# Shift and mask products of the prompt attention: 64-row tiles with the two heads beside each other

### What does this kernel compute?

```python
def masked_softmax(s, mask):
    s = jnp.where(mask, s.astype(jnp.float32), -jnp.inf)
    m = jnp.max(s, axis=-1, keepdims=True)
    ...
    e = jnp.exp(s - m)
    d = jnp.sum(e, axis=-1, keepdims=True)
    return e / jnp.where(d > 0, d, 1.0)
...
# compressed branch: 31 summaries of the keys, summary n ends at 16 n + 31
s = jnp.einsum('bqhd,bnd->bqhn', q, kc) * ATTN_SCALE
p = masked_softmax(s, (cmp_last[None, :] <= qpos[:, None])[None, :, None, :])
o_cmp = jnp.einsum('bqhn,bnd->bqhd', p.astype(q.dtype), vc)
...
# window branch; at 512 tokens it is causal attention, as are the selected and the block branch
s = jnp.einsum('bqhd,bkd->bqhk', q, k) * ATTN_SCALE
p = masked_softmax(s, mask[None, :, None, :])
return jnp.einsum('bqhk,bkd->bqhd', p.astype(q.dtype), v)
```

### Which lines change?

Shift and mask products contract over 64 rows in place of 128, head e in rows 64e to 64e + 63. `shift` now holds all 16 rows of branches and heads eight times over its partitions, written through a tile `XR`, and one `lset` takes the place of two. The causal mask becomes two products of 64 columns per head, the compressed mask of a column step one product of 512 columns per head in place of four of 128. The masks leave the constants and have a transfer of their own into space that other data use before, issued ahead of the first cached pages of the block attention; the first row step waits for it.

```diff
-C_ID, C_MASK, C_COVER, C_DELTA, C_HM, C_INVC, C_INVW, C_PICK, C_GSUM, C_HM4 = 0, 128, 318, 351, 359, 363, 395, 397, 413, 425
-NCONST = 429
+C_ID, C_COVER, C_DELTA, C_HM, C_INVC, C_INVW, C_PICK, C_GSUM, C_HM4 = 0, 128, 161, 169, 173, 205, 207, 223, 235
+NCONST = 239
+M_ID, M_ROW, M_COL, M_CMP = 0, HD, HD + 2 * P, HD + 4 * P
+NMASK = (M_CMP + T) // 2
...
+        XR = place("XR", [P, QT, P], F32, o_a + 16384 + 4096)
+        mask_words = place("mask_words", [P, NMASK], F32, o_vec + (V_PW + 146) * 4)
-        shift = place("shift", [P, 2, T], F32R, o_op + (KT + 2) * NT * 4 + 4096)
+        shift = place("shift", [P, T], F32R, o_op + (KT + 2) * NT * 4 + 4096)
...
# SyncE, load_lo
                     sp_.wait_ge(pool_mm, 2)
+                    sp_.dma_start(mask_words[:, :], a["masks"]).then_inc(masks_in, 16)
                     sp_.wait_ge(out_conv, 16 * 3)
                     load_unit(0)
                     load_unit(1)
...
# TensorE, row(n)
                     pe.wait_ge(vn_done, 1)
+                    pe.wait_ge(masks_in, 16)
...
-                            last = mm(psum[:, b + e, s * NCMP_P:(s + 1) * NCMP_P], masks[:, M_ID:M_ID + P],
-                                      masks[:, M_CMP + i * NCMP_P:M_CMP + (i + 1) * NCMP_P], start=False, stop=True, skip_group_check=True)
+                            half = slice(HD * e, HD * e + HD)
+                            last = mm(psum[:, b + e, s * NCMP_P:(s + 1) * NCMP_P], masks[half, M_CMP + i * P:M_CMP + (i + 1) * P],
+                                      masks[half, M_ID:M_ID + NCMP_P], start=False, stop=True, skip_group_check=True)
...
-                    for e in range(2):
-                        last = mm(psum[:, b + e, m - P:m], masks[:, M_ID:M_ID + P], masks[:, M_CAUS:M_CAUS + P],
-                                  start=False, stop=True, skip_group_check=True)
+                    for k in range(2):
+                        for e in range(2):
+                            half = slice(HD * e, HD * e + HD)
+                            last = mm(psum[:, b + e, m - P + HD * k:m - P + HD * k + HD], masks[half, M_ROW + k * P:M_ROW + (k + 1) * P],
+                                      masks[half, M_ID:M_ID + HD], start=False, stop=True, skip_group_check=True)
# TensorE, col(n)
-                    r = (0 if kind == "moba" else H * BRANCH[kind]) + 2 * t + e
-                    mm(out[e], pick[:, r:r + 1].to_broadcast([P, keys]), shift[:, int(kind == "moba"), lo:T],
-                       start=False, stop=False, skip_group_check=True)
-                for e in range(2):
-                    if kind == "cmp":
-                        for i in range(QT):
-                            last = mm(out[e][:, i * P:(i + 1) * P], masks[:, M_CMP + i * NCMP_P:M_CMP + (i + 1) * NCMP_P],
-                                      masks[:, M_ID:M_ID + P], start=False, stop=True, skip_group_check=True)
-                    else:
-                        last = mm(out[e][:, 0:P], masks[:, M_CAUS:M_CAUS + P], masks[:, M_ID:M_ID + P],
-                                  start=False, stop=True, skip_group_check=True)
+                    r = H * BRANCH[kind] + 2 * t + e
+                    half = slice(HD * e, HD * e + HD)
+                    mm(out[e], pick[half, r:r + 1].to_broadcast([HD, keys]), shift[half, lo:T], start=False, stop=False, skip_group_check=True)
+                if kind == "cmp":
+                    for e in range(2):
+                        half = slice(HD * e, HD * e + HD)
+                        last = mm(out[e], masks[half, M_ID:M_ID + NCMP_P], masks[half, M_CMP:M_CMP + T], start=False, stop=True, skip_group_check=True)
+                else:
+                    for k in range(2):
+                        for e in range(2):
+                            half = slice(HD * e, HD * e + HD)
+                            last = mm(out[e][:, k * HD:(k + 1) * HD], masks[half, M_COL + k * P:M_COL + (k + 1) * P],
+                                      masks[half, M_ID:M_ID + HD], start=False, stop=True, skip_group_check=True)
# TensorE, lset
-                        last = nc.tensor.transpose(psum[0:hi - lo, 2 + n, i * P:(i + 1) * P], nmR[:, i, lo:hi], ident)
+                        last = nc.tensor.transpose(psum[:, 2, i * P:(i + 1) * P], XR[:, i, :], ident)
# ScalarE, lset
+                    act.wait_ge(mm_done, N_IN_PANELS)
+                    fn(shift[:, :], psum[:, 2, :], ACT.Copy).then_inc(xth_done, 1)
# VectorE: prep, lse, lset
-                    nc.vector.tensor_copy(pick[:, :], cst[:, C_PICK:C_PICK + 16])
-                    ts(shift[:, :, :].rearrange("p a b -> p (a b)"), spread(cst[:, C_PICK], 2 * T), 0.0, None, ALU.mult).then_inc(pick_done, 1)
+                    nc.vector.tensor_copy(pick[:, :], cst[:, C_PICK:C_PICK + 16]).then_inc(pick_done, 1)
...
-                    tt(nmR[:, :, lo:hi], nmR[:, :, lo:hi], L, ALU.subtract).then_inc(x_done, 1)
+                    tt(XR[:, :, :].rearrange("p i (c r) -> p i c r", c=8)[:, :, :, lo:hi], spread_at(nmR[:, :, lo:hi], 2, 8), spread_at(L, 2, 8),
+                       ALU.subtract).then_inc(x_done, 1)
...
-                    tt(shift[32:32 + hi - lo, n, :], psum[0:hi - lo, 2 + n, :], shift[0:hi - lo, n, :].bitcast(F32), ALU.subtract).then_inc(bfree[2 + n], 1)
+                    for lo in (32, 96):
+                        low = slice(lo, lo + 32)
+                        last = tt(shift[low, :], psum[low, 2, :], shift[low, :].bitcast(F32), ALU.subtract)
+                    last.then_inc(bfree[2], 1)
```

More of the change, by code:

```diff
@@ L56 @@
 NCONSTS = 7
-C_ID, C_MASK, C_COVER, C_DELTA, C_HM, C_INVC, C_INVW, C_PICK, C_GSUM, C_HM4 = 0, 128, 318, 351, 359, 363, 395, 397, 413, 425
-NCONST = 429
-M_ID, M_CAUS, M_CMP = 0, 128, 256
+C_ID, C_COVER, C_DELTA, C_HM, C_INVC, C_INVW, C_PICK, C_GSUM, C_HM4 = 0, 128, 161, 169, 173, 205, 207, 223, 235
+NCONST = 239
+M_ID, M_ROW, M_COL, M_CMP = 0, HD, HD + 2 * P, HD + 4 * P
+NMASK = (M_CMP + T) // 2
 V_DW, V_DWB, V_CG, V_CB, V_PS, V_G1, V_B1, V_G2, V_B2, V_POS, V_W2, V_PW, V_PO = (
@@ L216, in timeline @@
     head = [(0, ("out_z", 0)), (0, ("prep", 0)), (0.3, ("zrow", 2)), (0.5, ("vrow", 0)), (0.6, ("vrow", 1)),
-            (2.5, ("lset", 0)), (2.6, ("lset", 1)), (3.3, ("own", 0)), (7.7, ("own", 1)), (12.1, ("own", 2)), (3.4, ("msplit", 0)), (7.8, ("msplit", 1))]
+            (2.5, ("lset", 0)), (3.3, ("own", 0)), (7.7, ("own", 1)), (12.1, ("own", 2)), (3.4, ("msplit", 0)), (7.8, ("msplit", 1))]
     units = []
@@ L315 @@
     if _k == "lset":
-        _banks = (2 + _n,)
+        _banks = (2,)
     for _b in _banks:
@@ L425, in build @@
         pick = place("pick", [P, 16], F32R, o_vec + (V_PW + 2) * 4 + 512)
+        mask_words = place("mask_words", [P, NMASK], F32, o_vec + (V_PW + 146) * 4)
+        assert V_PW + 146 + NMASK <= NVEC
         QNa = place("QNa", [P, B, 32])
@@ L472, in build @@
         ident = cst[:, C_ID:C_ID + P]
-        masks = cst[:, C_MASK:C_COVER].bitcast(BF16)
-        shift = place("shift", [P, 2, T], F32R, o_op + (KT + 2) * NT * 4 + 4096)
+        masks = mask_words[:, :].bitcast(BF16)
+        shift = place("shift", [P, T], F32R, o_op + (KT + 2) * NT * 4 + 4096)
         mblk = lambda v, k: v.rearrange("p (b s) -> p s b", s=2)[:, k, :]
@@ L501, in build @@
         moba_in = [sem(f"moba_in{i}") for i in range(4)]
-        win_in, state_in = sem("win_in"), sem("state_in")
+        win_in, state_in, masks_in = sem("win_in"), sem("state_in"), sem("masks_in")
         selv_in = [sem(f"selv_in{b}") for b in range(B)]
@@ L672, in acc_wait @@
                 if n >= NACC1 and n < NACC1 + 2:
-                    for k in range(4):
+                    for k in range(3):
                         pe.wait_ge(bfree[k], len(USES[k]))
@@ L799, in col @@
                     pe.wait_ge(pick_done, 1)
-                if kind == "moba" and (t, j) == (0, 0):
-                    bank_read(pe, 3, ("lset", 1))
                 lo = 0 if kind == "cmp" else j * P
@@ L909, in _ @@
                 elif kind == "lset":
-                    bank(2 + n, step)
-                    pe.wait_ge(x_done, n + 1)
-                    lo, hi = ((0, NGATE), (NGATE, 16))[n]
+                    bank(2, step)
+                    pe.wait_ge(x_done, 2)
                     for i in range(QT):
-                        last = nc.tensor.transpose(psum[0:hi - lo, 2 + n, i * P:(i + 1) * P], nmR[:, i, lo:hi], ident)
+                        last = nc.tensor.transpose(psum[:, 2, i * P:(i + 1) * P], XR[:, i, :], ident)
                     last.then_inc(xt_mm, 1)
@@ L1048, in _ @@
                     if b == 0:
-                        pe.wait_ge(bfree[3], len(USES[3]))
+                        read(pe, ACC[max(m for m in range(NACC1) if PAIR[m] == 1)])
                         mm(psum[:, 3, :], zeros[:, :], Psel[:, 0, :], start=True, stop=False, skip_group_check=True)
@@ L1234, in _ @@
                 elif kind == "lset":
[L1235 to L1239, removed]
+                    act.wait_ge(xt_mm, 1)
```

(27 more changed lines are left out.)

### What did one profiled run look like?

How to read it: one execution, slowest core, us unless ns; L and a number is a source line. 1 busy time by engine, 2 the same in 40 slices (tenths; PEclk the granted TensorE clock), 3 DMA queues, 4 the chain that set the end, 5 groups by cost and what they waited for, 6 DMA issues and landing times.

```text
span 786.9 us, 17011 instructions
## 1 busy us (share of the span) xinstructions
PE 749.6 (95%) x6744; PEld 657.1 (84%) x6744; DVE 433.1 (55%) x744; ACT 281.8 (36%) x542; POOL 197.9 (25%) x252
## 2 busy tenths in 40 slices
PE   9999999987987999999999999999999999999992
PEld 8998988864544445579989999999999999999991
DVE  4878995555644553456865566434563345533535
ACT  5232233544445321443435544222341233312124
POOL 0000626002324553002737722001110011100083
PEclk9999999989999999999999999999999999999996
DMA  9656763448789786422242223332233322323102
GB/s 338 182 152 174 212 184 94 183 172 307 263 282 315 231 276 190 148 63 74 81 169 99 82 86 103 122 94 81 81 102 97 98 81 82 107 94 95 54 1 108
DMA packets 64472, 113.26 MB, mean 144 GB/s; under 512 B 18921, under 2 KB 36074, under 8 KB 63722
## 3 DMA queue, kind: packets, MB, share of 16 engines
q1 hardware_dynamic: 58378, 95.92, 38.8%
q0 software_dynamic: 6016, 16.26, 5.9%
HBM read 107.72 MB, written 6.52 MB: 145 GB/s over the span
## 4 chain that ended last, share of the span: by engine, by line
PE 79%; DVE 7%; issue 4%; DMA 3%; ACT 3%; SPq 2%; POOLq 1%; POOL 0%; ACTq 0%; DVEq 0%
PE psum L724 58%; PE psum L733 4%; PE psum L841 2%; PE psum L809 2%; SPq L641 2%; DMA moba_lo<-in_moba_pages 2%; DMA moba_hi<-in_moba_pages 2%; PE psum L1005 1%; PE psum L812 1%; PE psum L778 1%; DVE yc L1580 1%; DVE wL L1511 1%; PE psum L993 1%; PE psum L855 1%; PE psum L751 1%
## 5 line engine op out<-in xcount | busy, mean ns | idle before, releaser
L1511 DVE TENSOR_TENSOR wL<-raw,wH 128x1024 fp32r<-128x1024 f32 (+1 forms) x92 | 117.7, 1280 | 94.7 <-ACT wH L1156 94.7
L1156 ACT ACTIVATE wH<-raw 128x1024 fp32r<-128x1024 f32 (+1 forms) x92 | 94.1, 1022 | 120.4 <-PE psum L724 119.9
L724 PE MATMUL psum<-oxH,wH 128*128 128x260 f32 (+1 forms) x512 | 105.0, 286 | 1.5 <-DVE wL L1511 0.9
L724 PE MATMUL psum<-oxH,wL 128*128 128x260 f32 (+1 forms) x512 | 103.9, 284 | 0.0
L724 PE MATMUL psum<-oxL,wH 128*128 128x260 f32 (+1 forms) x512 | 103.4, 283 | 0.0
L724 PE MATMUL psum<-hidH,wL 128*128 128x260 f32 x512 | 103.2, 283 | 0.0
L724 PE MATMUL psum<-hidH,wH 128*128 128x260 f32 x512 | 103.2, 283 | 0.0
L724 PE MATMUL psum<-hidL,wH 128*128 128x260 f32 x512 | 103.0, 283 | 0.0
L1475 POOL TENSOR_TENSOR hsq<-relu 128x520 f32<-128x520 f32 x32 | 33.7, 1054 | 218.7 <-ACT relu L1337 218.7
L724 PE MATMUL psum<-opH,wH 128*128 128x260 f32 x400 | 85.2, 294 | 2.1 <-DVE wL L1511 1.4
L724 PEld LDWEIGHTS psum<-oxH,wH 128*128 128x128 f32 x512 | 79.5, 189 | 3.3 <-issue 2.4
(11 more groups left out here) (357 smaller groups left out, 1139.8 us busy)
## 6 DMA issues: line engine op xcount, KB each, us to landing
raw<-in_panels SPq DMA_DIRECT2D x88, 512.0 KB, 3.6
nsa_ring<-in_nsa_pages SPq DMA_DIRECT2D x128, 96.0 KB, 2.2
moba_hi<-in_moba_pages SPq DMA_DIRECT2D x36, 256.0 KB, 4.8
moba_lo<-in_moba_pages SPq DMA_DIRECT2D x36, 256.0 KB, 4.6
moba_lo<-in_moba_pages POOLq DMA_DIRECT2D x28, 256.0 KB, 5.1
moba_hi<-in_moba_pages POOLq DMA_DIRECT2D x28, 256.0 KB, 5.2
selV<-in_selv_pages SPq DMA_DIRECT2D x80, 32.0 KB, 3.0
xres<-in_xT SPq DMA_DIRECT2D x8, 260.0 KB, 5.3
```

What stands on the lines that cost most here:

```text
L724: last = mm(out[:, hf, 0:cols], w, x[:, k, hf * HALF:hf * HALF + cols], start=(t == 0 and j == 0), stop=(t == KT - 1 and j == 2))
L1156: fn(wtiles(wH, wH3, n).rearrange("p a b -> p (a b)")[:, cols], raw[:, n % NRAW, cols], ACT.Copy).then_inc(h_done, 1)
L1511: tt(wtiles(wL, wL3, n).rearrange("p a b -> p (a b)")[:, cols], raw[:, n % NRAW, cols], wtiles(wH, wH3, n).rearrange("p a b -> p (a b)")[: ...
```

### How fast was the old version?

| What | Value |
| --- | --- |
| Time, median of 3 runs | 792.61 us (790.72 to 793.82) |
| Span of the profiled execution | 786.9 us |
| TensorE busy | 749.6 us, 95% of the span |
| VectorE, ScalarE, GpSimd busy | 433.1, 281.8, 197.9 us |
| Row steps (first to last query-key or mask product) | 152.6 to 240.3 us |
| Column steps (first to last) | 250.7 to 342.4 us |
| TensorE busy, 250 to 350 us | 97.64 of 100 us |
| Granted TensorE clock, 250 to 350 us | 1.00 |
| Window values (winV) issued at | 147.39 us |
| SyncE queue, 32 selV loads | issued 297.35 to 318.56 us |

### Faster or slower?

New time over old: 1.0077, so slower.

The changed kernel takes 796.83 us (median of 20 runs) beside 789.99 us for the kernel before on the same chips (median of 20 runs; the 792.61 us ahead of the prediction were three of them). The ratio is 1.0077, 95% interval 1.006 to 1.0095: about 6 us slower. Forecast was 789.5 us, 3 us faster than the 792.61 us that it started from.

A forecast was written before the change was run, and what follows sets the result against it. Column steps were taken as bound by an almost never idle TensorE, row steps partly by page transfers. Gross 5 us, less about 1 us waiting and 1.2 us stall, net near 3 us: 792.61 to 789.5 us, range 784.5 to 794.0.

The forecast's parts named there:

- The term "say 1.2 us": First row step: masks land near 154.5 us, step began at 152.6 us; stall of 0 to 2 us, taken as 1.2.
- The strongest counter-case: Stall of 2 us or more passes whole through page ring, side-by-side products bound by weight loads: about 795 us.
- the slower side: Whole kernel slower by over 0.5%: chance 0.08.
- its terms: Gross 5 us: column shift products 2.8 and 0.4, compressed masks 0.55 to 0.5 us, causal masks, tile height 1.
- half a stream: Column-step shift products: heads side by side on 64 rows save half, 0.19, 0.14, 0.09, 0.05 us at four lengths.
- 1 us for not changing from 64-row to 128-row tiles: Between query-key and shift product: keeping one tile height may give 1 us more.
- The forecast's second deduction: Column stage: TensorE waits for a value transfer ending at 320.03 us; about 1 us saved after 297 us becomes waiting.
- the forecast's 4 us: Gain without the mask stall: gross 5 us less about 1 us turned into waiting in the column steps.

### Why was the prediction wrong?

**The main cause.** The kernel became 0.77% slower because the masks, now a transfer of their own, arrive 8.7 us after TensorE needs them, and because TensorE then works at 1.2 GHz for part of the next 20 us. With the mask transfer alone moved ahead of the window transfers the kernel took 786.66 us, 0.65% faster than before (interval 0.33 to 0.96%). With only the transfer and the wait for it put into the kernel before, that kernel took 802.38 us, 1.47% slower (1.03 to 1.91%). The two numbers nearly close the sum: 11 to 12 us lost to the late masks, 5 us gained by the products, 6 us slower.

**The step that failed: when the masks land.** The prediction put them behind the two window transfers, at 154.5 us, and the stall at 0 to 2 us. But the two window transfers are not the last thing in the queue ahead of them: `load_post`, which issues them, goes on with eight pages of 256 KB before `load_lo` issues the masks. So they were issued at 153.43 us and not at 147.8, and took 7.46 us, since the queue ahead was full: the DMA engines' share was 1.00 to 1.05 from 150 to 165 us at 388 to 410 GB/s. The Trainium skill, in "DMA: Bandwidth & Descriptors", section "Queues, rings and completion order", says that each DMA engine consumes a queue's descriptors in ring order; the trace agrees, as the 272 KB transfer took 7.46 us behind two megabytes of pages, and 2.8 us when it was issued at 145.21 us with the DMA engines idle. The term "say 1.2 us" should have been 8.7.

**A term that was missing: the clock behind the stall.** The prediction had no price for it. In the stretches 160 to 165, 165 to 170 and 170 to 180 us the granted clock was 0.50, 0.72 and 0.66, where before it was 0.50, 0.82 and 1.00; from 190 to 220 us it fell again, to 0.76, 0.90 and 0.83, where before it stood at 1.00. In the kernel before with the stall, ten products thrown away during the wait held the clock at 1.00 and brought the time from 802.38 to 796.74 us (1.0147 to 1.0075). In the changed kernel the same products gave 794.22 us for 796.83, within the uncertainty. So a third to a half of the stall's price, 4 to 6 of 11.6 us, was the clock in one kernel. In the other that share is open: with the products the mean clock of three of its six timed executions was 0.986 or more, that of the other three 0.980 or less. The Trainium skill, in "TensorE: Matmul & The Clock Gate", section "What's actually happening", says that the default state is throttled and activity releases the throttle. The trace agrees: 1.00 while it was busy, 0.76 and then 0.50 while and after it stood.

**The strongest counter-case was named, and set aside.** The prediction's way to the slower side was a stall of 2 us or more that passes on whole, at 795 us. Its first half came true at four times the size; its second half, products bound by their weight loads so that nearly nothing comes back, did not. That its 795 us lies near the measured 796.83 us is luck: a larger stall, dearer than its length, and a gain that it left out make up the difference. The chance given to the slower side was 0.08.

**The gain per step was undersized.** The forecast was 5 us in all (its terms add up to 5.4). Start to start, the query-key, shift and mask products of a column step fell from 1.84 to 1.37 us at 512 columns, from 1.51 to 1.09 at 384, from 1.19 to 0.82 at 256 and from 0.92 to 0.56 at 128: six steps of each give 9.7 us, and the two compressed steps (2.11 to 1.64 us) 0.9 us. A row step of 128 keys fell from 0.64 to 0.47 us, 4.1 us over 24 steps if all gain as much. The forecast had no term for the row steps. For the two compressed steps it was right: 0.4 us for shift and 0.5 us for mask products, 0.9 us measured. It fell short in the 24 others. From the first query-key product to the first mask product they took 1.63 us at 512 columns and take 1.21 us, 0.70 and 0.39 us at 128: 0.42 and 0.31 us less, where half a stream is 0.19 and 0.05 us. So about a quarter of a microsecond per step came on top, near 6 us in all, and the forecast had put 1 us for not changing from 64-row to 128-row tiles. The trace shows where it comes from: the weight load of the shift products began 1.06 us after the query-key products before (332.73 behind 331.67 us), and begins 0.54 us after them now (342.93 behind 342.39 us), beside the second half of these products. That the equal tile height is the reason is argued; no run isolates it. The Trainium skill, in "TensorE: Matmul & The Clock Gate", section "The mechanism" of its part on row and column tiling, says that a weight load overlaps running products only where the row groups differ. The trace does not agree: this load starts while products on the same rows run, and in the kernel before, with nearly all products on 128 rows, products are busy for 95% of the span and weight loads for 84%, so that the two must overlap.

**Of some 15 us shed, 5 reach the end.** With the masks in time TensorE is freed of 10.6 us in the column steps, but in the profiled executions that stage is only 3.5 us shorter (89.5 for 93.0 us). The forecast's second deduction held: the queue that issues 32 value loads without a pause, and not TensorE, sets the product at 320 us (320.07 before, 319.81 with the masks early), and the wait there grew from 0.43 to 2.26 us; 1 us was forecast. Stretches of lower clock took more, 0.83 from 250 to 260 us and 0.91 from 320 to 340 us where before it was 1.00. The first column step also waits 1.57 us for the shift tile and not 0.84, as two subtractions in sequence must end before it. In the ten timed executions with the masks in time the mean granted clock was 0.979 (median), beside 0.987 for the kernel before in the same round. Within the 18 executions of the kernel before in the other round, a mean clock lower by 0.01 goes with a time longer by 7 us, so an estimate of the lower clock's part is 5 us; why the clock is lower isn't shown. The row stage is no shorter than before in the profiled executions (100.2 us beside 98.5); with the row part undone it took 102.1 us and the kernel 788.21 us for 786.66, which leaves its worth open. The net gain without the stall, 5 us, was near the forecast's 4 us, but by two errors that nearly cancel: more shed, and more of it turned into waits and a lower clock.

### What carries over to other kernels?

When a change moves data out of a load that was long there into one of its own, follow the issuing queue step by step to the new transfer, through every function called on the way, and add up what is queued ahead: where it lands against its first use is worth more than what the products save. A transfer needed soon goes ahead of large ones that are needed later; here one transfer issued 8.2 us earlier turned 0.77% slower into 0.65% faster. And the price of a stall on TensorE can be above its length: here 10.0 us of waiting cost the kernel before 11.6 us, and keeping the engine busy meanwhile gave a third to a half of that back.

### What was not expected of the hardware?

- Two heads on 64 rows each gain beyond the halved stream: behind a 64-row query-key product, the weights of a 64-row shift product load 0.54 us after it starts, those of a 128-row one 1.06 us after (512 columns). In the compressed steps (31 keys) no such gain is seen: from the query-key to the shift products it is 0.98 us in both kernels.
- A lighter stage on TensorE comes with a lower clock: with the masks in time and less to do, stretches at 0.83 (180 to 190 us) and 0.70 (230 to 240 us) appear where the kernel before had 1.00. The stretches are of single executions, but the mean clock of the timed ones is lower too (median 0.979 beside 0.987).
- Ten products whose result nobody reads made a kernel with a 10 us stall 0.7% faster.
